# Shifting the start, the copy of the old state and one gate in a transformer layer on eight cores

## The edit

It moves pieces in the order and splits one load:

- The sine and cosine of the positions (ScalarE, with four VectorE operations between them) stood ahead of the whole order; they are now pieces in it, behind the first squares and h.
- The first x, 1.5 MB in two halves on SyncE's queue, now goes with one half on SyncE's and one half on ScalarE's queue, and the two small loads for the tables move to ScalarE's queue.
- The copy of the old state goes from planned time 273.5 to 790.
- The gate of group 4 goes from planned time s + 124.0 to s + 191.0, that is behind the last down product of group 5. Since the p of group 5 can no longer wait for that gate, it gets a buffer of its own (peT5, in the place of the attention tiles), loaded at the first evacuation of group 5's down product.
- Many other planned times shift by a little.

```diff
-    o = [(P["tab"], ("tab", a, 0)), (P["xm"], ("xm", a, 0)), (P["xm"] + 1, ("xr", a, 0)),
+    o = [(P["tab"] if a else TIME["tab0"], ("tab", a, 0)), (P["xm"], ("xm", a, 0)), (P["xm"] + 1, ("xr", a, 0)),
...
-    "tab": 0.0, "xs": 0.0, "xs_step": 0.89, "xm": 9.5, "h": 11.5, "q": 17.0, "q_step": 4.58, "qr": 18.6, "u": 27.5,
+    "tab": 16.0, "xs": 0.0, "xs_step": 0.88, "xm": 9.5, "h": 11.5, "q": 20.0, "q_step": 3.44, "qr": 18.6, "u": 28.0,
...
-    "p1": 6.0, "p2": 0.0, "p": 0.0, "wpl": 138.0, "wpp": 242.0, "so": 102.0, "old": 273.5, "up0": 124.0, "us0": 1.73,
-    "dn0": 190.0, "ds0": 6.0, "x30": 243.0, "gt0": 252.0, "gs0": 2.15, "s1": 241.0, "period": 128.0, "us": 1.36,
-    "dn": 43.0, "ds": 8.0, "x3": 113.0, "gt": 121.5, "gs": 1.48, "us4": 1.09, "dn4": 37.5, "ds4": 5.37, "x34": 94.9,
-    "gt4": 124.0, "gs4": 3.09, "s5": 88.0, "us5": 1.23, "dn5": 62.5, "ds5": 3.94, "x35": 106.9, "gt5": 122.5,
-    "gs5": 1.59,
+    "p1": 4.0, "p2": 0.0, "p": 8.0, "wpl": 135.5, "wpp": 226.5, "so": 105.5, "tbs": 13.1, "tbc": 13.2, "tab0": 13.9,
+    "old": 790.0, "up0": 124.0, "us0": 1.73, "dn0": 190.0, "ds0": 6.0, "x30": 241.0, "gt0": 252.0, "gs0": 2.15,
+    "s1": 241.0, "period": 129.0, "us": 1.36, "dn": 43.0, "ds": 8.0, "x3": 113.0, "gt": 121.5, "gs": 1.34,
+    "us4": 0.93, "dn4": 34.0, "ds4": 5.37, "x34": 94.9, "gt4": 191.0, "gs4": 1.13, "s5": 87.0, "us5": 1.02,
+    "dn5": 62.5, "ds5": 2.35, "x35": 102.9, "gt5": 118.5, "gs5": 1.35,
...
+    peT5 = at("peT5", [128, 2 * W], BF16, o_pt)
...
+    def load_x0(e, j):
+
+        part = slice(4 * j * NC[0], 4 * (j + 1) * NC[0])
+        e.dma_start(out=xbuf[0][:, part], in_=xin[:, part]).then_inc(d_x0[j].sem, 16)
...
-            for f, k, tab in (("sin", 6, sinO), ("cos", 10, cosO)):
-                e.wait_ge(s_tabv.sem, s_tabv.at[k])
-                e.activation(out=tab[:], in_=kq[:, 0:146], func=AF.Sin).then_inc(s_tabs.sem, 1)
+            e.dma_start(out=invf_t[:], in_=invf[:, :]).then_inc(d_c["invf"].sem, 16)
+            e.dma_start(out=ang[:, 0:146], in_=pos.partition_broadcast(128)).then_inc(d_c["pos"].sem, 16)
+            load_x0(e, 1)
...
+                if kind == "tbs":
+                    e.wait_ge(s_tabv.sem, s_tabv.at[6])
+                    e.activation(out=sinO[:], in_=kq[:, 0:146], func=AF.Sin).then_inc(s_tabs.sem, 1)
+                elif kind == "tbc":
+                    e.wait_ge(s_tabv.sem, s_tabv.at[10])
+                    e.activation(out=cosO[:], in_=kq[:, 0:146], func=AF.Sin).then_inc(s_tabs.sem, 1)
+
+                    e.activation(out=warm[:], in_=ones_f[:, 0:1], func=AF.Ln)
...
                 if c == 1:
+                    e.wait_ge(d_x0[0].sem, 16)
                     e.wait_ge(d_x0[1].sem, 16)
...
                 elif kind in ("pe", "oe", "m4", "fe"):
+                    if (kind, g, i) == ("fe", NG - 1, 0):
+                        e.wait_ge(s_x2.sem, s_x2.at[g, 7])
+                        e.wait_ge(d_pe.sem, d_pe.at[g - 1])
+                        load_pe(g)
                     add_sq(e, (kind, g, i), M)
...
-                    if i == 7 and g + 1 < NG:
+                    if i == 7 and g + 2 < NG:
                         e.wait_ge(s_ple.sem, s_ple.at[g, 7])
                         load_pe(g + 1)
...
-            e.dma_start(out=invf_t[:], in_=invf[:, :]).then_inc(d_c["invf"].sem, 16)
-            e.dma_start(out=ang[:, 0:146], in_=pos.partition_broadcast(128)).then_inc(d_c["pos"].sem, 16)
-            for j in range(2):
-                part = slice(4 * j * NC[0], 4 * (j + 1) * NC[0])
-                e.dma_start(out=xbuf[0][:, part], in_=xin[:, part]).then_inc(d_x0[j].sem, 16)
+            load_x0(e, 0)
```

More of the change, by code:

```diff
@@ L93 @@
 PACE = {
[3 rows of a table removed]
-    "ps": 53.0, "pa": 53.0, "pv_step": 6.49, "cmP": 57.5, "ctP": 57.8, "cmA": 68.0, "ctA": 72.3, "out": 72.0,
-    "out_step": 1.46, "oe": 77.6, "m2": 94.5, "m3": 94.0, "m3_step": 1.95, "m4": 98.6, "m5": 123.5, "m6": 124.5,
[3 rows of a table added]
+    "ps": 53.0, "pa": 52.5, "pv_step": 5.62, "cmP": 58.5, "ctP": 57.8, "cmA": 68.0, "ctA": 72.3, "out": 72.0,
+    "out_step": 1.46, "oe": 78.1, "m2": 93.5, "m3": 94.0, "m3_step": 1.81, "m4": 100.6, "m5": 117.5, "m6": 142.5,
 }
 PACE0 = {
[3 rows of a table removed]
-    "ps": 55.0, "pa": 56.0, "pv_step": 3.85, "cmP": 50.5, "ctP": 53.3, "cmA": 67.5, "ctA": 67.3, "out": 70.5,
-    "out_step": 1.27, "oe": 73.6, "m2": 84.0, "m3": 86.0, "m3_step": 1.7, "m4": 88.6, "m5": 109.5, "m6": 113.0,
[3 rows of a table added]
+    "ps": 55.0, "pa": 57.0, "pv_step": 3.85, "cmP": 50.5, "ctP": 53.3, "cmA": 67.5, "ctA": 66.8, "out": 70.5,
+    "out_step": 1.27, "oe": 73.6, "m2": 84.5, "m3": 86.0, "m3_step": 1.95, "m4": 89.6, "m5": 109.5, "m6": 113.0,
 }
 TIME = {
[6 rows of a table removed]
[6 rows of a table added]
 }
@@ L120, in order @@
     o += [(T["cm"] + 9 * j, ("cm", 0, j)) for j in range(4)]
-    o += [(T[k], (k, 0, 0)) for k in ("wpl", "wpp", "so", "old", "esk", "pwp")]
+    o += [(T[k], (k, 0, 0)) for k in ("wpl", "wpp", "so", "old", "esk", "pwp", "tbs", "tbc")]
     o += second_part(0, T["up0"], T["us0"], T["dn0"], T["ds0"], T["x30"], T["gt0"], T["gs0"])
@@ L748, in _ @@
                         last = e.matmul(ps[:, mlp_bank(("ple", g, i)), 0:M], lhsT=wp[:, k, i * 128:(i + 1) * 128],
-                                        rhs=peT[:, k * M:(k + 1) * M], start=(k == 0), stop=(k == 1))
+                                        rhs=(peT5 if g == NG - 1 else peT)[:, k * M:(k + 1) * M], start=(k == 0), stop=(k == 1))
                     last.then_inc(s_ple.sem, 1)
@@ L775, in _ @@
                 ev = (kind, g, i)
-                if kind == "esk":
+                if kind == "tbs":
[5 more added lines that the diff above has]
+                    e.activation(out=warm[:], in_=ones_f[:, 0:1], func=AF.Ln)
+                elif kind == "esk":
                     e.wait_ge(d_c["sink"].sem, 16)
@@ L971, in _ @@
             e.tensor_scalar(out=K, in0=A, scalar1=-PI, scalar2=PI, op0=ALU.max, op1=ALU.min).then_inc(s_tabv.sem, 1)
[L972 to L979, removed]
             for kind, g, i in ORDER:
                 N, M = NC[g], NR[g]
-                if kind == "tab":
+                if kind == "tbc":
+                    e.wait_ge(s_tabs.sem, s_tabs.at["sin"])
+                    e.tensor_scalar(out=K, in0=A, scalar1=PI / 2, scalar2=None, op0=ALU.add).then_inc(s_tabv.sem, 1)
+                    e.wait_ge(s_tabv.sem, s_tabv.at[7])
+                    e.tensor_scalar(out=A, in0=K, scalar1=PI, scalar2=2 * PI, op0=ALU.is_gt, op1=ALU.mult).then_inc(s_tabv.sem, 1)
+                    e.wait_ge(s_tabv.sem, s_tabv.at[8])
+                    e.tensor_tensor(out=K, in0=K, in1=A, op=ALU.subtract).then_inc(s_tabv.sem, 1)
+                    e.wait_ge(s_tabv.sem, s_tabv.at[9])
+                    e.tensor_scalar(out=K, in0=K, scalar1=-PI, scalar2=PI, op0=ALU.max, op1=ALU.min).then_inc(s_tabv.sem, 1)
+                elif kind == "tab":
                     e.wait_ge(s_tabs.sem, s_tabs.at["cos"])
@@ L1178, in load_pe @@
             def load_pe(g):
-                e.dma_start(out=peT[:, 0:2 * NR[g]], in_=pein[:, EOFF[g]:EOFF[g] + 2 * NR[g]]).then_inc(d_pe.sem, 16)
+                e.dma_start(out=(peT5 if g == NG - 1 else peT)[:, 0:2 * NR[g]], in_=pein[:, EOFF[g]:EOFF[g] + 2 * NR[g]]).then_inc(d_pe.sem, 16)
             e.memset(ones_f[:], 1.0).then_inc(s_init.sem, 1)
```

## The computation

```python
h   = RMSNorm(x)
[q | k | v | u] = h @ w_in                     # 1024 -> 512 + 128 + 128 + 512
q, k = rope(q), rope(k)                        # cos and sin tables of the positions
attn   = sliding window attention (128), 8 heads, 2 kv heads, sink logits
pooled = (trailing mean of u over 2/4/8/16 - u) @ pool_w * pool_scale
x  += RMSNorm(concat(RMSNorm(attn), RMSNorm(pooled)) @ w_out)
x  += RMSNorm(relu(RMSNorm(x) @ w_up)^2 @ w_down)       # 1024 -> 4096 -> 1024
x  += sigmoid(x @ w_ple_gate + b) * (p @ w_ple)         # the gate
# also out: the last 128 keys and values of each sequence. For the samples, 120 of
# these are copied from the old state (sk_raw -> kold_s, sv_raw -> vold_s).
```

## The kernel as it stood

| | |
|---|---|
| median of three runs | 982.47 us |
| profiled execution | 983.11 us, span 981.5 us, slowest core 5 |
| spans of the eight cores | 969.5 to 981.5 us |
| PE (TensorE matmul) busy | 819.0 us, 83% |
| DVE, ACT, POOL busy | 493.3, 407.1, 410.2 us |
| PE busy from 400 to 940 us | 93% or more in each 100 us up to 800 us, then 27.73 of 30 us or more in each stretch |
| PE busy from 0 to 20 us | 0.00 us |
| PE busy from 940 to 960 us | 6.94 of 20 us, granted clock 0.75, then 0.50 |
| DMA, busy share from 20 to 120 us | 1.03 to 1.04 |

### Its profile

One profiled execution on the slowest core, in us unless ns is written; L12 is line 12 of the kernel. 1 busy time (PEld: TensorE's weight loads), 2 busy tenths in 40 slices (PEclk: granted clock), 3 DMA queues, 4 the chain that ended last, 5 costly groups with the idle time before them and its releaser, 6 DMA issues.

```text
span 981.5 us, 17285 instructions; the slowest of 8 cores (969.5 to 981.5 us)
## 1 busy us (share of the span) xinstructions
PE 819.0 (83%) x5134; PEld 474.6 (48%) x5134; DVE 493.3 (50%) x883; ACT 407.1 (41%) x846; POOL 410.2 (42%) x464
## 2 busy tenths in 40 slices
PE   0747577968759959988999987999989999999955
PEld 0425244735445535544655544656445566555623
DVE  4756964996045242454596363696363630432031
ACT  3144454354235240556560546550655531443122
POOL 4045634563283220437560537550537512214144
PEclk9957878979898889999999999999999999999977
DMA  7999988998874594335753336662344755556621
GB/s 192 178 190 171 139 204 239 200 220 233 205 257 145 178 235 155 124 134 190 246 187 118 130 129 225 215 212 94 133 139 165 239 199 192 210 182 227 221 86 65
DMA packets 28185, 176.79 MB, mean 180 GB/s; under 512 B 4512, under 2 KB 5792, under 8 KB 9760
## 3 DMA queue, kind: packets, MB, share of 16 engines
q1 hardware_dynamic: 20800, 139.70, 41.7%
q0 software_dynamic: 7296, 35.98, 20.9%
HBM read 176.00 MB, written 32.90 MB: 213 GB/s over the span
## 4 chain that ended last, share of the span: by engine, by line
PE 56%; DVE 14%; DMA 13%; issue 8%; POOL 6%; ACT 3%; DVEq 0%; POOLq 0%; ACTq 0%; SPq 0%
PE ps L727 21%; PE ps L712 17%; PE ps L738 4%; PE ps L545 3%; DMA ring<-scr_up 3%; DVE ff L1167 3%; DMA xbuf<-xin 3%; DMA ring<-w_down 3%; DMA ring<-scr_dn 2%; DMA wi<-w_in 2%; PE ps L553 2%; PE ps L692 2%; DVE rot L1148 2%; PE ps L518 2%; POOL accP L508 2%
## 5 line engine op out<-in xcount | busy, mean ns | idle before, releaser
L727 PE MATMUL ps<-h1T,ring 128*128 128x384 bf16 (+1 forms) x1536 | 252.0, 321 | 18.8 <-DMA ring<-scr_dn 11.8
L712 PE MATMUL ps<-rot,ring 128*128 128x384 bf16 (+1 forms) x1440 | 239.3, 324 | 15.3 <-DMA ring<-scr_up 7.9
L727 PEld LDWEIGHTS ps<-h1T,ring 128*128 128x128 bf16 x1536 | 149.1, 99 | 119.1 <-issue 36.1
L712 PEld LDWEIGHTS ps<-rot,ring 128*128 128x128 bf16 x1440 | 141.4, 99 | 110.3 <-issue 28.4
L1162 DVE TENSOR_TENSOR h1T<-hr 128x384 bf16<-128x384 bf16 (+1 forms) x192 | 102.5, 546 | 138.5 <-ACT hr L898 137.5
L508 POOL TENSOR_TENSOR accB<-accB,sq 128x384 f32<-128x384 f32 (+1 forms) x42 | 41.6, 990 | 244.8 <-ACT sq L766 243.8
L898 ACT ACTIVATE hr<-ps 128x384 bf16<-128x384 f32 (+1 forms) x192 | 89.1, 469 | 107.5 <-PE ps L712 89.6
L508 POOL TENSOR_TENSOR accP<-accP,sq 128x384 f32<-128x384 f32 (+1 forms) x102 | 104.7, 1026 | 29.0 <-ACT sq L766 25.2
L738 PE MATMUL ps<-rot,ring 128*128 128x384 bf16 (+1 forms) x384 | 72.3, 327 | 17.0 <-ACT rot L920 16.2
L692 PE MATMUL ps<-catT,ring 128*128 128x384 bf16 (+1 forms) x352 | 67.1, 342 | 16.0 <-DVE catT L1136 9.9
L1255 POOL TENSOR_TENSOR ff<-ff,th 128x384 f32<-128x384 f32 (+1 forms) x40 | 37.9, 951 | 71.3 <-DVE th L1173 71.0
(11 more groups left out here) (148 smaller groups left out, 999.6 us busy)
## 6 DMA issues: line engine op xcount, KB each, us to landing
ring<-scr_dn SPq DMA_DIRECT2D x42, 1024.0 KB, 5.9
ring<-scr_up SPq DMA_DIRECT2D x40, 1024.0 KB, 6.1
ring<-scr_gate SPq DMA_DIRECT2D x12, 1024.0 KB, 4.9
ring<-scr_out SPq DMA_DIRECT2D x9, 1024.0 KB, 5.5
xbuf<-xin SPq DMA_DIRECT2D x5, 1536.0 KB, 8.9
ring<-w_down POOLq DMA_DIRECT2D x6, 1024.0 KB, 15.6
scr_dn<-ring SPq DMA_DIRECT2D x6, 1024.0 KB, 9.8
y<-ff POOLq DMA_DIRECT2D x16, 384.0 KB, 6.7
```

Of the source, the lines that this page charges most:

```text
L712: last = e.matmul(ps[:, mlp_bank((kind, g, i)), 0:M], lhsT=buf[:, k * 512 + (i % 4) * 128:k * 512 + (i % 4) * 128 + 128], rhs=rot_of(g, M) ...
L727: last = e.matmul(ps[:, bank, 0:M], lhsT=buf[:, k * 128:(k + 1) * 128], rhs=h1T[:, k, 0:M], start=(k == 0), stop=(k == 31))
```

## A guess before measuring

TensorE was taken as bound by one load queue mid-run, its own work in the last stage until the end gap, and the first sum of squares at the start; 982.5 - 9.4 - 7.5 - 1 = 964.6, with shifts 966 us, range 957 to 977.

## Measured

Change in run time: -2.6%.

The changed kernel takes 956.13 us (median, 954.01 to 958.35) against 981.67 us in the same comparison: a ratio of 0.9741 with a 95% interval of 0.9712 to 0.9769, that is 25.4 us less. Each ratio has an interval of 0.2 to 0.4% to either side, so that a difference of two is known to some 4 us.

A forecast was written before the change was run, and what follows sets the result against it.

The forecast's parts named there:

- Its mechanism: Middle of the run: the old-state copy, issued on the load queue ahead of a down-weight block, costs TensorE 9.4 us.
- The first term: Last stage: the gate of the last group but one leaves TensorE's busy stretch for the end gap, 13.0 us.
- The second: Last stage: about five GpSimd adds between its own eight start the last gate 5 to 6 us later.
- The step that failed: Other places in the order: the shifts may cost a few us, taking 964.6 us to 966.
- The other terms: Old-state copy in mid-run 9.4 us, moved gate at the end 7.5 us, earlier first x at the start 1 us.
- The start: Start of the kernel: first x on two queues starts work earlier, but w_in blocks come at memory speed; 1 us gained.
- The feared end: Slow case: copy delays end gate blocks, GpSimd takes back 13.0 us, shifted order adds waits; about 987 us, slower 0.07.
- The first two terms: Slow case, at the end: copy holds up gate blocks by 9.4 us; GpSimd's two streams take back 13.0 us.

## Afterwards

### Why the prediction was right in its direction and too cautious in its size

**The main cause.** Put back one by one, the three parts of the change account for 10.4 us (the copy of the old state), 7.6 us (the shifted order) and 4.8 us (the moved gate) of the 25.4 us, each known to some 4 us. The largest is the copy. It stood in the middle of the run, just ahead of a down product, and moved 1.97 MB from memory to memory while TensorE needed the next weights: a block of them was 22.80 us on its way and TensorE waited 9.4 us for it. With the copy put back alone the kernel takes 967.88 us and is 10.4 us slower again. The prediction had 9.4 us for it, the longest wait of TensorE for a down block on the slowest core. The size is right, but the agreement is in part luck: of what came back with the copy only 4.5 us in the mean of the cores are that wait, and the rest is waits for other blocks and matmuls at a lower clock.

**Its mechanism put the cost in the wrong place.** The prediction read the cost from the place in the queue: the copy is issued on SyncE's queue ahead of the block. With the copy at the same place but issued by ScalarE on its own queue, the kernel is still 8.5 us slower than the changed one, and TensorE waits 10.7 us for an up block on the slowest core. The copies hold the 16 DMA engines themselves: 32 packets of 61,440 bytes, two rounds of 16, 3.6 to 6.1 us each, and while the 16 of a round are under way no packet of weights starts on the slowest core. The weights that are issued on any queue share those engines. The Trainium skill says so on its page "DMA: Bandwidth & Descriptors", section "Issuing engines are not separate DMA queues": transfers end up on the same 16 engines, whichever engine starts them. The runs agree, with 0.9828 of the time of the kernel before on a queue of its own and 0.9847 on the shared one. Cut into pieces of 4,096 bytes the copies cost 5.7 us in place of 8.5.

**The moved gate.** The gate of the last group but one now stands behind the last down product, where TensorE had a gap. It was to bring 7.5 us: 13.0 us out of the busy stretch, 5 to 6 us given back. With that gate put back alone the kernel takes 962.13 us, 4.8 us more than the changed one. The first term holds: with the gate put back, the last down product ends 13.5 us later. The second was too small: 8.2 us are given back (39.4 us from the end of the down product to the end of the last gate, in place of 31.2). The prediction counted five adds of that gate on GpSimd between the eight of the last group, and five there are. It left out what they do to the engine beside it. VectorE scales each piece that GpSimd then adds. A scaling takes 0.6 us where GpSimd is idle, but in the changed kernel two of them took 4.14 and 2.75 us on the slowest core, while GpSimd did adds of both streams one after the other, and each ended 0.43 us after the last of these adds. On the eight cores the first of the two takes 1.9 to 4.1 us and the second 2.7. Both lie on the chain to the last gate. That GpSimd's adds hold the scaling up is read from these times; no run changed it alone. The copy adds a little: the gate block issued behind it needs 16.08 us to land, and on four of the eight cores TensorE waits 1.9 to 3.1 us for it.

**The step that failed** is the one for the shifted order. The prediction said that other places in the order "may cost a few us" and added 1.4 us for them. With the planned times of the first parts, the casts, the small loads and the middle groups put back, the kernel is 7.6 us slower: they brought time. This one term is 9.0 us out, and the forecast gain of 16.5 us fell 8.9 short of the 25.4 measured. The other terms cancel: the copy brought 1.0 more than forecast, the gate 2.7 less, and the start with all that does not add up 1.6 more. Part of it could have been read before: TensorE waited 8.1 us on core 6 of the kernel before (8.5 in the mean of the cores) for the sum of squares of group 0's down product, while GpSimd first did residual adds and squares of group 2. The shifts bring the wait to 5.9 us in the mean, and in the mean the gate of group 0 begins 20.9 us after the end of its down product in place of 23.4. No single place explains it: with three planned times of the residual adds put back the wait is 7.5 us, but the kernel only 1.4 us slower. By the traces, of the 9.4 us that the old planned times cost again in the profiled executions 4.9 fall between the down products of groups 0 and 1, and 3.8 behind them, up to group 5's up product. Which of the many entries do it stays open.

**The start** was to bring 1 us. It was not run alone. TensorE's first matmul begins 3.5 us sooner in the median (18.5 in place of 22.0 us), but at the start of the first down product only 0.5 us of it is left. Why is not shown; the DMA engines are as busy there in both kernels (a share of 0.79 to 1.05 from 20 to 222 us). The three parts that were put back add up to 10.4 + 4.8 + 7.6 = 22.8 us; 2.6 us stay for the start and for what does not add up, which is within the intervals.

**The feared end** did not come. The prediction's slow case was that the copy holds up the gate blocks, that GpSimd's adds for the last two groups take all 13.0 us back, and that the new order adds waits, about 987 us in all. The first two terms only undo the gains of the copy and of the gate, which leaves 981.5 us; for the other 5.5 us it gave no row. The copy does delay the gate blocks, GpSimd's adds for two gates do take time back, and both together cost 8.2 us, less than the 13.0 that the move brings.

### What to carry to other kernels

A large copy from memory to memory costs at the DMA engines, whichever queue issues it: on another queue it still cost 8.5 us here in place of 10.4. A place in the run where few loads are urgent helps. Where an engine that is the bottleneck has a gap at the end, work moved into it returns its full time only if the engines that must finish the gap's own chain are free; here 13.0 us moved gave 4.8. Count the pieces of each of these engines in order, and look in the trace at whether one engine's instruction grows longer while another works. A long list of shifted times should be read for the waits that it can remove, with the same care as for the waits that it can add.

### What the runs showed that was not expected

The copies' packets of 61,440 bytes took 2.5 to 5.2 us in the median of a core, 12 to 25 bytes per ns; the fastest took 2.27 us, 27 bytes per ns, which is also the rate of the weight packets of 8,192 bytes (0.31 us). Packets of 4,096 bytes took 0.16 us in the median (26 bytes per ns), but 0.18 to 0.31 us in the mean. So the size of a packet does not set its rate by itself; what slowed the large ones on most cores stays open.

On the order in which an engine serves its queues, the Trainium skill says on its page "DMA: Bandwidth & Descriptors", section "Queues, rings and completion order", that it takes turns packet by packet. The trace agrees: with the large copies on a queue of their own, 6 to 17 weight packets start on each core between the two rounds of large packets, and while all 16 of a round are under way almost none does (4 in all on the eight cores). The earlier landing of the weights with small pieces, 8.2 to 16.2 us in place of 18.4 to 23.2, fits that too, but is no proof, since the engine time fell as well.

VectorE's scaling and GpSimd's adds hardly overlap at the end of the run. With the other gate out of the way each of the eight scalings but the first two takes 1.35 us, and ends 0.42 us after GpSimd's add of the piece before; the first, with GpSimd idle, takes 0.62. So the eight adds, which take 1.0 us each where they run without VectorE beside them, come only every 1.27 us.

A wait of TensorE can cost more than its length. With the copy put back, TensorE waited 5.9 us for the down block; before the wait its granted clock was 1.00 of full speed (2.4 GHz), in the 5.6 us behind it 0.50 (1.2 GHz). 48 matmuls took 10.80 us there, and 7.96 before the wait, so that 2.8 us came on top. From 300 to 400 us the mean granted clock is 0.91 in the kernel before and 1.00 in the changed one.
